# An eighth weight buffer in both expert stages of a two-block network, and another rotation of the buffers

## What was changed

There is an eighth bay (number 7) for the expert stages. It has two parts: columns 0 to 3583 in a new tile, and columns 3584 to 4095 in the first 512 columns of uT. The space for the new tile comes from the scratch for software DMA queues, set to 2048. A load of that bay is two DMAs, of 1792 KB and 256 KB, and its user waits for both. The rotation of the bays is another one in the first expert stage; in the second, bay 7 is put at the end. The loop at the end of a stage takes its three bays from the rotation, so they become 3, 6, 5 (before 5, 3, 6) and 6, 1, 2 (before 0, 3, 6).

```diff
-ROUNDS = {"mix1": (0, 1, 2), "moe0": (3, 6, 4, 1, 2, 0, 5), "mix2": (0, 1, 2, 4), "moe1": (0, 3, 6, 1, 2, 4, 5)}
+ROUNDS = {"mix1": (0, 1, 2), "moe0": (4, 1, 3, 6, 5, 2, 0, 7), "mix2": (0, 1, 2, 4), "moe1": (0, 3, 6, 1, 2, 4, 5, 7)}
...
+        extra = sb("extra", [P, 7 * 512])
...
+        SPLIT = 7 * 512
+        bays.append((extra[:, :], flat(uT)[:, 0:BLK - SPLIT]))
+
+        def weights(W, at, n):
+
+            if isinstance(W, tuple):
+                return W[0][:, at:at + n] if at < SPLIT else W[1][:, at - SPLIT:at - SPLIT + n]
+            return W[:, at:at + n]
...
-            eng.wait_ge(w_full[loads[w]["bay"]], 16 * (loads[w]["nth"] + 1))
+            eng.wait_ge(w_full[loads[w]["bay"]], (32 if loads[w]["bay"] == 7 else 16) * (loads[w]["nth"] + 1))
...
+                if x["bay"] == 7:
+                    sp.dma_start(bay[0], s[x["b"], :, 0:SPLIT]).then_inc(w_full[7], 16)
+                    sp.dma_start(bay[1], s[x["b"], :, SPLIT:BLK]).then_inc(w_full[7], 16)
+                    return
...
+                elif first and loads[w]["bay"] == 7:
+                    sp.wait_ge(moe[0]["sums_ps"], 1)
...
+                elif w == at[2] + ROUNDS["moe1"].index(7):
+                    job_wait(sp, J["gates2", 3, 0])
...
-                                            W[:, k * 512 + g * 256:k * 512 + (g + 1) * 256], start=k == 0,
+                                            weights(W, k * 512 + g * 256, 256), start=k == 0,
...
-                                            W[:, c * D + g * 512:c * D + (g + 1) * 512], start=c == 0, stop=c == 3,
+                                            weights(W, c * D + g * 512, 512), start=c == 0, stop=c == 3,
...
-    nc = bacc.Bacc("TRN2", target_bir_lowering=False, num_devices=1)
+    nc = bacc.Bacc("TRN2", target_bir_lowering=False, num_devices=1, dynamic_dma_scratch_size=2048)
```

More of the change, by code:

```diff
@@ L39 @@
 RING = 3
-BAYS = 7
+BAYS = 8
 BLK = 4096
```

## What the kernel has to compute

```python
def _hier_moe(u, p):
    ...
    combine = jnp.einsum('nk,nke->ne', top_w, jax.nn.one_hot(eid, N_EXPERTS, dtype=jnp.float32))
    y = jnp.zeros(t.shape, jnp.float32)
    for e in range(N_EXPERTS):
        h = jax.nn.silu(t @ p['w_exp_gate'][e]) * (t @ p['w_exp_up'][e])
        y = y + combine[:, e:e + 1] * (h @ p['w_exp_down'][e])
```

## The kernel as it stood

| what | value |
|---|---|
| median of 3 runs | 1606.4 us |
| profiled execution: its time, its span | 1604.28 us, 1602.5 us |
| PE busy | 1503.2 us (94%) |
| chain that ended last | PE 75%, DMA 20%, DVE 4%, ACT 1% |
| HBM traffic | 271 GB/s over the span |
| waits of PE for expert weights, 560 to 1160 us | 24.5 us in 23 waits |
| the same, 1250 us to the end | 6.9 us in 7 waits |

### One profiled run, no edit

One profiled execution on the slowest core, in us unless ns is written; L12 is line 12 of the kernel. 1 busy time (PEld: TensorE's weight loads), 2 busy tenths in 40 slices (PEclk: granted clock), 3 DMA queues, 4 the chain that ended last, 5 costly groups with the idle time before them and its releaser, 6 DMA issues.

```text
span 1602.5 us, 20200 instructions
## 1 busy us (share of the span) xinstructions
PE 1503.2 (94%) x8752; PEld 995.9 (62%) x8752; DVE 493.3 (31%) x1102; ACT 218.5 (14%) x428; POOL 16.7 (1%) x37
## 2 busy tenths in 40 slices
PE   4999999999999989999999898899999899999986
PEld 2876644575688877555555554547787786555543
DVE  1546686453101125132211111114123223121213
ACT  1100100121111103211111011002022013111101
POOL 0000000000000000000000000000010000000000
PEclk8999999999999999999999999999999999999999
DMA  9523213464344375799999999995553637899994
GB/s 391 208 105 119 106 59 118 164 221 184 133 157 157 117 307 217 294 427 428 426 427 426 427 427 427 428 407 218 139 190 116 250 140 277 372 427 427 427 410 172
DMA packets 33468, 435.53 MB, mean 272 GB/s; under 512 B 4048, under 2 KB 5592, under 8 KB 7144
## 3 DMA queue, kind: packets, MB, share of 16 engines
q1 hardware_dynamic: 29376, 423.64, 65.2%
q10 hardware_dynamic: 2328, 6.15, 1.5%
q0 software_dynamic: 1680, 4.52, 0.8%
HBM read 431.67 MB, written 2.62 MB: 271 GB/s over the span
## 4 chain that ended last, share of the span: by engine, by line
PE 75%; DMA 20%; DVE 4%; ACT 1%; issue 0%; SPq 0%; ACTq 0%; DVEq 0%
PE PP L732 25%; PE PP L982 14%; PE PP L743 13%; DMA RA<-in_w_moe 8%; PE PP L997 7%; DMA ring<-in_w_moe 6%; PE MB L972 4%; DMA KQ<-in_w_moe 4%; PE PP L963 1%; DMA ring<-in_w_glu 1%; PE PP L721 1%; PE MB L829 1%; DMA ring<-in_w_ada 1%; PE MB L811 1%; PE MB L886 1%; PE MB L832 1%
## 5 line engine op out<-in xcount | busy, mean ns | idle before, releaser
L732 PE MATMUL PP<-uT,ring 128*128 128x256 f32 x1088 | 238.9, 382 | 4.7 <-DMA ring<-in_w_glu 3.8
L732 PEld LDWEIGHTS PP<-uT,ring 128*128 128x128 f32 x1088 | 208.0, 192 | 34.9 <-issue 5.3
L982 PE MATMUL PP<-ring,const 128*64 128x256 f32 x1312 | 149.1, 381 | 16.8 <-DMA ring<-in_w_moe 11.6
L982 PEld LDWEIGHTS PP<-ring,const 128*64 128x64 f32 x1312 | 95.3, 137 | 76.7 <-DMA ring<-in_w_moe 18.4
L743 PE MATMUL PP<-ring,uT 128*128 128x512 f32 x288 | 125.0, 593 | 0.0
L1221 DVE SCALAR_TENSOR_TENSOR ZC<-ZC,vec 128x256 f32<-128x256 f32 x240 | 116.4, 485 | 8.6
L972 PE MATMUL MB<-V 64*128 64x256 f32 x800 | 112.9, 402 | 1.7 <-DVE V L1612 1.7
L1593 DVE TENSOR_SCALAR V<-V 128x1 f32<-128x1 f32 x50 | 7.7, 153 | 321.4 <-PE PP L982 321.4
L743 PEld LDWEIGHTS PP<-ring,uT 128*128 128x128 f32 x288 | 54.6, 190 | 66.9 <-issue 66.9
L972 PEld LDWEIGHTS MB<-V 64*128 64x128 f32 x800 | 69.2, 186 | 33.8 <-issue 29.2
L1607 DVE SCALAR_TENSOR_TENSOR V<-V 128x256 f32<-128x256 f32 x100 | 48.5, 485 | 118.0 <-PE MB L972 94.6
(11 more groups left out here) (336 smaller groups left out, 1527.3 us busy)
## 6 DMA issues: line engine op xcount, KB each, us to landing
ring<-in_w_moe SPq DMA_DIRECT2D x61, 2048.0 KB, 20.9
RA<-in_w_moe SPq DMA_DIRECT2D x25, 2048.0 KB, 18.9
ZC<-in_w_moe SPq DMA_DIRECT2D x25, 2048.0 KB, 19.3
KQ<-in_w_moe SPq DMA_DIRECT2D x20, 2048.0 KB, 22.4
Vc<-in_w_moe SPq DMA_DIRECT2D x19, 2048.0 KB, 21.0
ring<-in_w_ada SPq DMA_DIRECT2D x12, 2048.0 KB, 8.5
ring<-in_w_gates SPq DMA_DIRECT2D x7, 2048.0 KB, 8.4
ring<-in_w_v SPq DMA_DIRECT2D x5, 2048.0 KB, 8.1
```

Of the source, the lines that this page charges most:

```text
L732: ins = pe.matmul(out[:, c, :], W[:, k * width + at:k * width + at + P], X[:, k, :], start=k == 0, stop=k == K - 1)
L982: ins = pe.matmul(bank[q][SLOTS * g:SLOTS * (g + 1), 0:L], x[:, k, :], W[:, k * 512 + g * 256:k * 512 + (g + 1) * 256], start=k == 0, stop ...
```

## On the chip

Change in run time: -0.26%.

Over 20 runs of each, the changed kernel took 1601.18 us (median, 1599.32 to 1610.22) and the kernel before 1607.86 us (1602.94 to 1612.31). The ratio of the two is 0.9974, with a 95% interval of 0.9963 to 0.9984: it is faster by 0.26%, which is 4.2 us of 1606.4 (2.6 to 5.9). The medians lie 6.7 us and the means 5.0 us apart: twelve runs of the changed kernel took 1599.3 to 1601.9 us, and eight, all at a granted clock of 0.983 or lower, 1604.8 to 1610.2. The profiled execution took 1600.07 us, with a span of 1598.3 us.

The account below looks back on a forecast made before the run. The prediction took the weight stream to bound the late part of both expert stages. It summed 1606.4 - 9.8 (one load ahead per stage) + 2.4 (split loads) to 1599 us, range 1594.5 to 1604 us.

Parts of the forecast that it names:

- The stream was the limit, and there was idle DMA time for one more load: Late in both expert stages DMA runs gapless at 422 to 427 GB/s; before 630.48 us its share is only 0.38.
- 4.9 us in each stage: Both expert stages: the stream stands one 2048 KB load further on, so each ends 4.9 us sooner, 9.8 us together.
- PE has more wait than that to give back: Both expert stages: PE's wait before the change was said to exceed the 4.9 us gained in each.
- Splitting the load costs 0.17 us, 2.4 us in all: 14 of 16 bay 7 loads, in the full stream: 8 more packets per DMA engine, about 21 ns each over the rate.
- The smaller scratch costs nothing: Scratch for software DMA queues: making it smaller to house the new tile should cost no time.
- 1606.4 - 9.8 + 2.4: a saving of 7.4 us: Whole kernel: 1606.4 us less 9.8 for both stages plus 2.4 for split loads, 1599 us; faster by over 0.3% at 0.74.
- The strongest way to slower: 1.2 us for each small part, 1613 us: 14 split loads: each 256 KB part costs 1.2 us beyond its bytes, 17 us, giving about 1613 us; slower at 0.06.

## Review

### Why the prediction was right on the stages and wrong on the whole

The main cause of the measured gain is the one that was forecast: in each expert stage the weight stream is the limit late on and ends the stage, and the eighth buffer takes one 2048 KB load into time in which the DMA engines stood still. With idle matmuls in PE's waits, in both kernels, the eighth buffer in the first stage alone gave 4.7 us, in the second alone 3.2 us, and in both 8.2 us (1603.07 to 1594.83 us). In the first stage the buffers also got another order, and no run separates the two. Of this gain the changed kernel as it is keeps only a part, because between the stages TensorE ran at its lower clock for longer than before: 3.5 us lost in one pair of traces, 3.6 in another.

- *The stream was the limit, and there was idle DMA time for one more load.* Right. The DMA share from 620 to 630 us went from 0.38 to 1.00, and the load sits at 613 us in the queue. From its first gate matmul to its last down projection the first stage became 4.14 us shorter, and 4.00 in a second pair of traces.
- *4.9 us in each stage.* Right for the first: 4.14 us plus about 0.7 us for the split. Too much for the second, which became 3.03 us shorter in the first pair of traces and 0.46 in the second pair; there a drop of the clock cost 1.7 us, and with such drops taken off, four traces with the eighth buffer and four without give 3.0 us. The loop at its end turns over three buffers. With the stream one load further on, it ran out of free buffers in the loop's first item, and the rate fell to 346 GB/s for ten microseconds, where it was 428: 1.9 us lost. The prediction looked at the start of the stage for idle time, and not at its end for buffers. That the 1.9 us are what is missing from 4.9 is read from the traces; no run gave the loop other buffers.
- *PE has more wait than that to give back.* Right: 24.5 and 6.9 us before, and 21.1 and 4.5 us were still there after.
- *Splitting the load costs 0.17 us, 2.4 us in all.* Too much. From 680 to 1060 us the bytes of the trace's packets give 426.8 GB/s before and 426.1 after, which is 0.7 us over ten split loads, 0.07 each; for all 14 that is about 1 us. The price came from another queue, whose packets were 2.7 KB on average. The count was slightly off as well: the changed kernel moved 2304 more packets, 9 per split load and engine and not 8.
- *The smaller scratch costs nothing.* Nothing was seen: the software queue kept its 1680 packets and its share of 0.8%, and with the smaller scratch, but the old order and seven buffers in the first stage, that stage took 462.80 us against 462.97.
- *1606.4 - 9.8 + 2.4: a saving of 7.4 us.* The two sizes that were off cancelled in the stages, which gave 7.2 us in the first pair of traces; that is luck. The step that failed is a term that the sum put at nothing without a reason: that the rest of the program stays as long as it was. Between the stages the changed kernel took 241.8 and 242.0 us in two traces, the one before 238.3 and 238.4, because PE ran more of that stretch at 1.2 GHz. With the waits there filled, both take 236.78 us. So 3.5 us of the 7.2 went back in the first pair, which leaves 3.7; by the ratio 4.2 us were measured.
- *The strongest way to slower: 1.2 us for each small part, 1613 us.* It did not come: a split load cost 0.07 us.

The gain has several figures: 4.2 us by the ratio, 5.0 by the means of the 20 runs and 6.7 by their medians, which lies near the forecast 7.4. The median of the changed kernel stands among its twelve runs of 1599.3 to 1601.9 us; the eight of 1604.8 to 1610.2 us, at lower clocks, pull the mean up. Why the ratio is lower still is not shown. Over more runs, those at a granted clock of 0.985 to 0.988 have medians of 1607.54 and 1600.63 us, 6.9 us apart, but 22 of 49 runs of the kernel before were at 0.989 or above, with a median of 1603.41 us, and none of 27 runs of the changed kernel was. That the lower clock costs the time between the stages is shown by filling the waits; what makes the clock fall there in the one kernel and not in the other is not.

### What to carry to other kernels

Where a stream of loads ended a stage, a further buffer was worth at most one load, once per stage: there was idle transfer time before the stream filled up, and at the stage's end there had to be enough buffers to keep it full. Look at both ends. A gain on the transfers is then to be read at points of the chain, stage by stage, because a part that the change does not touch can give some of it back through TensorE's clock, and one pair of traces is not enough: here the span of the changed kernel was 4.2 us shorter in one pair and 1.2 us longer in the other. Filling PE's waits with idle matmuls in both kernels made the part between the stages equal (236.78 us); it took the kernel before from 1606.89 to 1603.07 us and the changed one from 1601.18 to 1594.83. It did not remove every drop: single ones of 1.7 us stayed inside the stages.

### What the runs showed of the hardware

The granted clock fell in one kernel and not in the other behind a wait of PE that was equally long (2.71 us) and ahead of the same matmuls, in two traces of each: 80 of them took 15.8 us at the full clock and 18.9 us where it fell. The Trainium skill, on its page "TensorE: Matmul & The Clock Gate" (Part 1: The HAM clock gate), names two states of the array's clock, 1.2 and 2.4 GHz, and says that the number of slow matmuls at the start of one kernel differs from run to run. The trace agrees on the first with its 3.09 us for matmuls that take 1.71 at the full clock, at a granted clock of 0.51 from 1185 to 1190 us; on the second, the granted clock from 20 to 40 us was 0.70 and 0.59 in the two traces of the changed kernel. The runs of the kernel before ranged from 0.981 to 0.993 in their mean clock and from 1602.8 to 1612.8 us, while the drop near 1185 us was there in both traces of the changed kernel.

A second, small DMA behind a large one cost 0.07 us in a full queue. The Trainium skill, on its page "DMA: Bandwidth & Descriptors" (Anatomy of one DMA), gives a single DMA of the software path a fixed cost of about 2 us, most of it until the last write is confirmed. The loads here are on the hardware path, with others queued behind them, and nothing like it was seen in the rate: 426.1 GB/s with the split loads and 426.8 without.
